# Attention outputs transposed by DMA instead of by TensorE, in an encoder layer on eight cores

### What is the reference?

```python
def layer(x, hist, p):
    x = half_swiglu(x, norm_ffn1, ffn1_w_in, ffn1_w_out)
    h = rmsnorm(x, norm_mix)
    u, q, k, v, ga, gb = jnp.split(h @ w_in, SPLITS, axis=-1)
    q = rmsnorm(q.reshape(B, S, N_HEADS, HEAD_DIM), q_norm)
    k = rmsnorm(k.reshape(B, S, N_KV_HEADS, HEAD_DIM), k_norm)
    ...
    ya = multiscale_pool(u, hist_or_none, pool_w, pool_b, pool_scale)
    yb = swa(q, k, v, sinks)          # prompt chunks, or samples with cached rows
    g_a, g_b = jax.nn.sigmoid(ga + b_gate[0]), jax.nn.sigmoid(gb + b_gate[1])
    x = x + (g_a * (ya @ w_pool_proj) + g_b * (yb @ w_attn_proj)) @ w_out
    return half_swiglu(x, norm_ffn2, ffn2_w_in, ffn2_w_out)
```

### Which lines change?

A prompt unit's output goes from its tile straight into `qT` by a transposing DMA, which SyncE issues behind the division; `unit_tr` is left with the samples. The output tile is doubled (`yt`, `yt2`), and units take the two in turn. `qT` is laid out as chunk, head pair, query in place of head pair, token, so that the DMA's target is one contiguous run of 512 elements per partition; all that read or write `qT` follow. The new tile's address is behind the query buffer and the four gate tiles.

```diff
-    qT, e = at("qT", [128, 8, TM], BF16, m0)
+    qT, e = at("qT", [128, TM // 64, 8, 64], BF16, m0)
...
+    yt2, e = at("yt2", [128, 4, 128], BF16, m0 + 8 * TM * 2 + 4 * KC * GW * 2)
...
-    r_yt, r_tg, r_hb = R("yt"), R("tg"), R("hbg")
+    r_tg, r_hb = R("tg"), R("hbg")
+    yts, r_yts = [yt, yt2], [R("yt"), R("yt2")]
...
             P.dve(lambda: V.scalar_tensor_tensor(
-                out=qT[:, m, c0 - HALO:c0 - HALO + n], in0=ps[:, bk, 0:n], scalar=cv_[:, C_GQ:C_GQ + 1], in1=rd[:, 0:n],
+                out=qT[:, (c0 - HALO) // 64:(c0 - HALO + n) // 64, m, :], in0=ps[:, bk, 0:n].rearrange("p (c q) -> p c q", q=64),
+                scalar=cv_[:, C_GQ:C_GQ + 1], in1=rd[:, 0:n].rearrange("p (c q) -> p c q", q=64),
...
-                                      rhs=qT[:, 4 * h:4 * h + 4, tm:tm + 64], start=True, stop=True),
+                                      rhs=qT[:, pc - 2, 4 * h:4 * h + 4, :], start=True, stop=True),
...
     def unit_pv(u):
...
+        k = ucnt["y"] % 2
+        ucnt["y"] += 1
+        yo, ryo = yts[k], r_yts[k]
...
-            P.dve(lambda: V.tensor_tensor(out=yt[:, nb_ * h:nb_ * h + nb_, :].rearrange("p b (x d) -> p (b x) d", d=64),
+            P.dve(lambda: V.tensor_tensor(out=yo[:, nb_ * h:nb_ * h + nb_, :].rearrange("p b (x d) -> p (b x) d", d=64),
                                           in0=v_[:, :, 0:64], in1=d_.unsqueeze(2).to_broadcast([128, k2, 64]), op=ALU.mult),
-                  r=[bank[3 + h], r_dn2[h]], w=[r_yt] + al_yt)
+                  r=[bank[3 + h], r_dn2[h]], w=[ryo] + ([] if k else al_yt))
+
+        if kind == "m":
+            P.dma("sp", lambda: nc.sync.dma_start_transpose(
+                out=qT[:, x - 2, :, :].rearrange("p m q -> p (m q)").rearrange("p (b z) -> p b z", b=4), in_=yo[:, :, :]),
+                r=[ryo], w=[r_q[x]])
+        u.append((yo, ryo))
 
     def unit_tr(u):
-        kind, x, pt, rpt = u
-        nb_ = 4 if kind == "m" else 2
-        for b in range(nb_):
-            P.pe(lambda: T.transpose(out=psb[:, 5, 128 * b:128 * b + 128], in_=yt[:, b, :], identity=cb[:, 2, :]),
-                 r=[r_yt, r_id], w=[bank[5]], sig=(b == nb_ - 1))
+        kind, s, pt, rpt, (yo, ryo) = u
         if kind == "m":
-            nq, tm, pc = 64, 64 * x - HALO, x
-        else:
-            nq, tm, pc = 32, TM - 64 + 32 * x, NCH - 1
-        P.dve(lambda: V.tensor_copy(out=qT[:, :, tm:tm + nq], in_=psb[:, 5, 0:8 * nq].rearrange("p (m q) -> p m q", m=8)),
-              r=[bank[5]], w=[r_q[pc]])
+            return
+        for b in range(2):
+            P.pe(lambda: T.transpose(out=psb[:, 5, 128 * b:128 * b + 128], in_=yo[:, b, :], identity=cb[:, 2, :]),
+                 r=[ryo, r_id], w=[bank[5]], sig=(b == 1))
+        P.dve(lambda: V.tensor_copy(out=qT[:, NCH - 3, :, 32 * s:32 * s + 32], in_=psb[:, 5, 0:256].rearrange("p (m q) -> p m q", m=8)),
+              r=[bank[5]], w=[r_q[NCH - 1]])
...
-                P.pe(lambda: T.matmul(ps[:, bp, 0:n], lhsT=w[:, 8 + x, :], rhs=qT[:, x, mm0:mm0 + n], start=(x == 0),
+                P.pe(lambda: T.matmul(ps[:, bp, 0:n], lhsT=w[:, 8 + x, :], rhs=qT[:, mm0 // 64:(mm0 + n) // 64, x, :], start=(x == 0),
```

More of the change, by code:

```diff
@@ L909, in build @@
     assert cnt["bk"] % 7 == 0 and cnt["sq"] % 4 == 0, (cnt["bk"] % 7, cnt["sq"] % 4)
-    ucnt = {"k": 0}
+    ucnt = {"k": 0, "y": 0}
     def unit_scores(pc):
@@ L916, in unit_scores @@
         pt, rpt = PT[k], r_PT[k]
-        tm = 64 * pc - HALO
         for i in range(3):
@@ L928, in unit_scores @@
                                            bias=cv_[:, col:col + 1]), r=[bank[x] for x in range(a, z)] + [r_c], w=[rpt] + al_PT[k])
-        return ("m", pc, pt, rpt)
+        return ["m", pc, pt, rpt]
     def samp_scores(s):
@@ L934, in samp_scores @@
         pt, rpt = PT[k], r_PT[k]
-        tm = TM - 64 + 32 * s
         pc = NCH - 1
@@ L940, in samp_scores @@
                                       lhsT=ksT[:, s, h, i, :, :].rearrange("p a b -> p (a b)"),
-                                      rhs=qT[:, 4 * h:4 * h + 4, tm:tm + 32], start=True, stop=True),
+                                      rhs=qT[:, NCH - 3, 4 * h:4 * h + 4, 32 * s:32 * s + 32], start=True, stop=True),
                      r=[r_ks, r_q[pc]], w=[bank[0]], sig=(i == 1 and h == 1))
@@ L950, in samp_scores @@
                                    bias=cv_[0:64, C_ZERO:C_ZERO + 1]), r=[bank[1], r_c], w=[rpt] + al_PT[k])
-        return ("s", s, pt, rpt)
+        return ["s", s, pt, rpt]
     def unit_pv(u):
```

### What did one profiled run look like?

One profiled execution on the slowest core, in us unless ns is written; L12 is line 12 of the kernel. 1 busy time (PEld: TensorE's weight loads), 2 busy tenths in 40 slices (PEclk: granted clock), 3 DMA queues, 4 the chain that ended last, 5 costly groups with the idle time before them and its releaser, 6 DMA issues.

```text
span 1455.2 us, 23963 instructions; the slowest of 8 cores (1449.3 to 1455.2 us)
## 1 busy us (share of the span) xinstructions
PE 1426.1 (98%) x8317; PEld 785.1 (54%) x8317; DVE 619.9 (43%) x1191; ACT 391.0 (27%) x640; POOL 139.3 (10%) x214
## 2 busy tenths in 40 slices
PE   5999999999999999999999999999999999999998
PEld 2555555555555455555776555555555555555554
DVE  2536226223422485565666444563262251253235
ACT  5620110111011356566554222442101101101110
POOL 2010000000000045561000000000000000000000
PEclk9999999999999999999999999999999999999999
DMA  9743410331011341225111812224404204200015
GB/s 228 170 63 51 71 32 15 48 54 30 1 30 32 96 185 27 27 35 86 31 30 30 246 30 44 66 45 80 69 12 73 44 2 73 44 1 1 1 37 203
DMA packets 43765, 88.86 MB, mean 61 GB/s; under 512 B 25504, under 2 KB 27104, under 8 KB 42368
## 3 DMA queue, kind: packets, MB, share of 16 engines
q0 software_dynamic: 17936, 57.32, 22.3%
q1 hardware_dynamic: 25712, 30.01, 6.3%
HBM read 114.97 MB, written 18.38 MB: 92 GB/s over the span
## 4 chain that ended last, share of the span: by engine, by line
PE 93%; DMA 1%; ACT 1%; issue 1%; POOL 1%; DVE 1%; SPq 0%; DVEq 0%; POOLq 0%; ACTq 0%
PE ps L503 44%; PE ps L564 22%; PE ps L1083 4%; PE ps L1078 4%; PE ps L1099 4%; PE ps L1003 3%; PE ps L834 3%; PE ps L1016 2%; PE ps L962 1%; PE ps L769 1%; PE ps L446 1%; PE ps L921 1%; DMA X<-xin 1%; PE ps L990 1%; DVE hT L460 0%
## 5 line engine op out<-in xcount | busy, mean ns | idle before, releaser
L503 PE MATMUL ps<-hT,ring 128*128 128x448 bf16 (+1 forms) x3520 | 652.1, 348 | 4.2 <-DVE hT L460 3.9
L503 PEld LDWEIGHTS ps<-hT,ring 128*128 128x128 bf16 x3520 | 344.9, 98 | 309.4 <-issue 8.7
L517 DVE TENSOR_TENSOR Abuf<-ps,sl 128x448 bf16<-128x448 f32 (+1 forms) x220 | 134.0, 611 | 481.8 <-PE ps L503 463.4
L564 PE MATMUL ps<-Abuf,Wo 128*128 128x448 bf16 (+1 forms) x1760 | 330.9, 347 | 0.0
L516 ACT ACTIVATE sl<-ps 128x448 bf16<-128x448 f32 (+1 forms) x220 | 116.7, 533 | 728.2 <-PE ps L503 723.4
L564 PEld LDWEIGHTS ps<-Abuf,Wo 128*128 128x128 bf16 x1760 | 172.2, 98 | 151.1
L568 DVE SCALAR_TENSOR_TENSOR X<-ps,X 128x448 f32<-128x448 f32 (+1 forms) x320 | 195.5, 611 | 115.2 <-PE ps L564 113.5
L392 POOL DMA_DIRECT2D ring<-wst x71 | 38.2, 539 | 904.1 <-PE ps L503 604.9
L460 DVE SCALAR_TENSOR_TENSOR hT<-X,colv,rstd 128x448 bf16<-128x448 f32 (+1 forms) x120 | 76.6, 669 | 38.4 <-ACT rstd L457 38.4
L1003 PE MATMUL ps<-hT,ring 128*128 128x448 bf16 (+1 forms) x320 | 63.7, 342 | 0.1
L1083 PE MATMUL ps<-qT,ring 128*128 128x448 bf16 (+1 forms) x320 | 63.7, 342 | 0.0
(11 more groups left out here) (104 smaller groups left out, 838.0 us busy)
## 6 DMA issues: line engine op xcount, KB each, us to landing
ring<-wst POOLq DMA_DIRECT2D x63, 512.0 KB, 6.2
Wo<-wo POOLq DMA_DIRECT2D x12, 768.0 KB, 10.8
xsp<-X SPq DMA_DIRECT2D x5, 1792.0 KB, 6.2
X<-xsp SPq DMA_DIRECT2D x5, 1792.0 KB, 17.7
X<-xin POOLq DMA_DIRECT2D x8, 896.0 KB, 30.0
y_out<-X SPq DMA_DIRECT2D x6, 896.0 KB, 3.6
ring<-wst POOLq DMA_DIRECT2D x8, 384.0 KB, 8.5
Wo<-wo POOLq DMA_DIRECT2D x4, 512.0 KB, 5.3
```

Source lines behind the costliest of these rows:

```text
L503: P.pe(lambda: T.matmul(ps[:, bks[x][half], 0:n], lhsT=w[:, kc, 128 * half:128 * half + 128], rhs=hT[:, kc, c0s[g]:c0s[g] + n], start=(kc ...
L517: P.dve(lambda: V.tensor_tensor(out=Abuf[:, jj, c0s[g]:c0s[g] + n], in0=ps[:, bu, 0:n], in1=slt[i][:, 0:n], op=ALU.mult), r=[bank[bu], r_s ...
L564: P.pe(lambda: T.matmul(ps[:, bk, 0:n], lhsT=Wo[b][:, jj, 128 * m:128 * m + 128], rhs=Abuf[:, jj, c0s[g]:c0s[g] + n], start=(jj == 0), sto ...
```

### How long did it take before?

| before | |
|---|---|
| time, median of 3 runs | 1454.92 us (1454.78 to 1455.09) |
| profiled execution, its own time / span of its slowest core | 1456.26 us / 1455.2 us |
| TensorE matmul busy over the span | 1426.1 us, 98% |
| VectorE busy over the span | 619.9 us, 43% |
| ScalarE busy over the span | 391.0 us, 27% |
| TensorE matmul busy from 702 to 728 us | 26.00 us |
| VectorE busy from 702 to 728 us | 15.92 us |
| mean share of the 16 DMA engines from 702 to 728 us | 0.12 |
| transposes of `yt` by TensorE | 132 of 128x128, from 676.9 to 797.8 us |
| copies into `qT` by VectorE | 34, 425 ns each for a prompt unit |

### Faster or slower?

New time over old: 0.9975, so close to no change.

| | before | after |
|---|---|---|
| time, median of 11 runs each | 1455.09 us | 1452.35 us |
| ratio after to before, 95% interval | | 0.9975, 0.9967 to 0.9984 |
| span of the slowest core in the profiled execution | 1455.2 us | 1450.6 us |
| spans of all cores | 1449.3 to 1455.2 us | 1445.1 to 1450.6 us |
| from the first scores of a unit to the first matmul of the next loop, mean of 8 cores | 133.7 us | 129.5 us |

The medians take in some executions in which a half of the chip ran at a lower clock, and the ratio leaves them out, so the ratio is the figure to take: 0.25%, about 3.6 us.

What follows compares the result with a forecast made beforehand. TensorE, busy all the time in the stretch with the attention units, was taken as the bound. 1454.9 us less 7.0 for the transposes plus 2 for weight loads gave 1450 us, range 1446.5 to 1505.

Steps and rivals of the forecast that it cites:

- What the transposes were worth: Prompt attention units: four TensorE transposes fewer shorten each of 32 units by 0.22 us, 7.0 us in all.
- What does not count: VectorE's copy out of PSUM, off the path, and the query buffer's new layout: nothing expected from either.
- The time of the transposing transfer: 128 KB DMA per prompt unit: 5.3 us to landing, taken from a plain transfer of the same queue.
- the 5.9 us until the tile is wanted again: Prompt units: 2 x 3.61 - 1.30 = 5.9 us for the transfer before VectorE stalls, TensorE soon behind.
- The strongest rival: Transposing transfer takes 10.6 us: round 5.95 us in 32 units, time about 1523 us; slower in all had 0.42.
- What is given back: Transfers beside weight loads in the attention units: seven loads cost some 0.3 us each, 2 us in all.

### Why was the prediction right, and which term was off?

The kernel became 3.6 us faster (ratio 0.9975). The main cause: TensorE, which was busy all the time in the stage of the attention units, lost 128 transposes, four in each of 32 prompt units, and every undisturbed round there, from the scores of one unit to those of the next, went from 3.83 to 3.61 us (from 3.19 to 2.97 us where the token group is short). That gain is 7.2 us a core; 3.2 us of it came back as waits for an output tile, because the transposing transfers that run beside a weight load land late.

*What the transposes were worth: right.* The prediction took 0.22 us a unit, from the start of the transposes to the start of the next group, in place of the 0.39 us listed as busy, which overlap their neighbours, and got 7.0 us. Undisturbed rounds shrank by 0.22 us. With a third output tile, where no round from the third on is disturbed, the part of the stage from there on is 118.89 us on the mean of the cores, 126.05 before: 7.2 us less. By the busy time it would have been 12.5 us.

*What does not count: right.* VectorE also lost 32 copies of 425 ns, 13.6 us, off the path; the 0.22 us of TensorE in each of 32 units account for the gain without them. The new layout of the query buffer alone, with the transposes kept, gave a ratio of 1.0003 (0.9993 to 1.0013), and the loop that reads the buffer next took 112.5 us as before.

*The time of the transposing transfer: too long.* The prediction had no row for it and took that of a plain 128 KB transfer, 5.3 us, which just fitted into the 5.9 us until the tile is wanted again. Alone it landed in 2.4 us, so there was more room than was thought. The strongest rival, a transfer of 10.6 us in every unit and a time of 1523 us, did not come about.

*What is given back: right in kind, too small.* The prediction put the loss on the weight loads, seven times 0.3 us, 2 us in all, an estimate for which it gave no working. It was 3.2 us on the mean of the cores (122.05 us from the third round on, against 118.89 with three tiles): 1.4 us in the tenth round, 0.6 in the last but one, 1.0 in the tail behind the last prompt scores, where the first sample's unit waits for the tile of a late prompt unit, and 0.1 elsewhere. Two numbers were off. Beside a load of 512 KB the transfer took 5.5 to 7.4 us on core 0, where it takes 2.4 us alone; and the time until the tile is wanted is not 5.9 us there but 3.61 + 2.97 - 1.30 = 5.3 us, because a load starts when a weight block is done with, right before the short token group. Nor did seven loads cost alike: the first, of 384 KB, brought no wait on core 0. Beside the other six VectorE waited 1.0 to 2.2 us each, and about 1 us of a wait fell into time in which VectorE had been idle anyway: waits of 1.01, 1.09 and 1.22 us cost TensorE 0, 0.2 and 0.3 us, waits of 2.13 and 2.16 us cost it 1.2 and 0.9 us. That the forecast of 1450 us came as near to 1454.9 x 0.9975 = 1451.3 us as it did is so in part luck: the gain was worked out, but 0.3 us a load was a guess.

That the long weight loads and the wait for the tile are both needed for the loss is shown from both sides. With the seven loads cut to 64 KB each (most of their weights left out) and two tiles, no round from the third on was disturbed and the ratio was 0.9955 (0.9940 to 0.9970). With the loads whole and three tiles, transfers still took up to 9.0 us, no round from the third on was disturbed either, and the ratio was 0.9960 (0.9947 to 0.9974). Both leave 118.9 us from the third round on. With one tile, VectorE waited in every prompt unit and the ratio was 1.0215: without the doubled tile the change would have been a loss.

The loads are not all that makes a transfer late. In the kernel after, on all eight cores, the transfer beside the first 512 KB load, which makes the tenth round long, took 7.1 to 8.2 us, and three packets of the DMA queues that the profile names "instruction" were in flight with it; beside the third and the fourth such load it took 5.3 to 6.0 us, with one such packet or none. With the loads cut to 64 KB, transfers with such a packet in flight still took up to 5.8 us, those without at most 3.1 us, and no round was disturbed. So the fetching of instructions seems to be what turns a late transfer into a costly one in the tenth round. No run took it away, so its share of the 3.2 us stays open.

The Trainium skill, in "DMA: Bandwidth & Descriptors", section "Issuing engines are not separate DMA queues", says that transfers run on the same 16 DMA engines and interleave, whichever engine started them. The trace agrees as far as it goes: the transposing transfers go through SyncE's queue and the weight loads through GpSimd's, and beside a load a landing rises from 2.4 to as much as 7.4 us on core 0. That the shared engines are the way in which a load delays a transfer was not tested by itself.

In time, 3.6 us are less than the 4.2 us by which the whole stage, from the first scores to the next loop, shrank on the mean of the cores; the slowest core sets the time, and the second round of the stage differs from core to core by up to 2.4 us in the two profiles, the kernel before included, for a reason that was not followed.

### What carries over to other kernels?

Price a removed group of matmuls by the distance from its first start to the next group's first start, not by its listed busy time. When work moves from a full engine to a DMA, compare its landing beside the other transfers (bulk loads, and instruction packets too), not alone, with the time until its buffer is wanted in the shortest of the rounds; one more buffer was the cure here, where the landing was longer. A wait on an engine with idle time cost, here, only about what exceeded that idle time.

### What did the runs show of the hardware?

A transposing transfer of 128x512 bf16 from SBUF to SBUF took 1.19 us to issue and landed 2.4 us after its issue when nothing ran beside it, sooner than the plain 128 KB transfer of the same queue, which writes an output (5.3 us in the kernel before, 3.4 us in the one after; whether it ran alone was not looked at). With the weight loads cut to 64 KB, a transposing transfer with instruction packets beside it landed in up to 5.8 us. It moves in small pieces: the hardware queue has 43,120 packets in the kernel after and 25,712 before, 544 more for each of the 32 transfers. In the kernel with one output tile, in which TensorE often stood still, the granted clock of TensorE was 0.91 from 700 to 740 us on core 0, so for a part of that stretch it ran at the lower of its levels of 1.2 and 2.4 GHz.
